# Turned conv output in place, output weights behind it, one SiLU for the samples, and x copies ahead of a mean square

**Trace summary.** The page is one execution under the profiler, slowest core; times in us unless marked ns, Lnnn a source line. Parts: engine busy times, 40 slices in busy tenths (PEclk is TensorE's granted clock), DMA queues, the critical chain, the costliest instruction groups (busy, mean ns, idle before and its releaser), DMA issues.

```text
span 526.5 us, 9172 instructions; the slowest of 8 cores (522.6 to 526.5 us)
## 1 busy us (share of the span) xinstructions
PE 509.1 (97%) x3316; PEld 288.3 (55%) x3316; DVE 299.3 (57%) x629; ACT 176.9 (34%) x261; POOL 91.4 (17%) x121
## 2 busy tenths in 40 slices
PE   7799999999999999999999999998999999999994
PEld 3689445667767777655544455544454444444441
DVE  3344463223585699867588788775575333434443
ACT  3578741111111111153243654456541011111211
POOL 1013221008044080031122201000000000001000
PEclk9899999999999999999999999998999999999999
DMA  8995956708244171440012469999532645445642
GB/s 249 322 336 191 205 114 124 181 2 152 40 82 83 31 139 26 73 90 11 2 52 45 81 116 132 114 109 132 83 44 44 200 153 142 140 129 151 188 148 80
DMA packets 49680, 62.32 MB, mean 118 GB/s; under 512 B 35995, under 2 KB 36363, under 8 KB 49091
## 3 DMA queue, kind: packets, MB, share of 16 engines
q1 hardware_dynamic: 43715, 45.19, 35.3%
q0 software_dynamic: 5632, 16.25, 20.6%
q10 hardware_dynamic: 288, 0.29, 0.2%
HBM read 60.16 MB, written 11.13 MB: 135 GB/s over the span
## 4 chain that ended last, share of the span: by engine, by line
PE 88%; DVE 4%; issue 3%; DMA 2%; ACT 2%; POOL 1%; DVEq 0%; SPq 0%; POOLq 0%; ACTq 0%
PE pp L361 29%; PE pp L406 21%; PE pp L516 21%; PE pp L445 8%; PE pp L419 4%; DMA s_xf<-x 2%; DVE s_smv L909 1%; PE pp L345 1%; PE pp L470 1%; ACT s_sl L699 1%; DVE s_sml L922 1%; ACT s_xT L606 1%; PE pp L327 1%; POOL s_sml L1202 1%; PE pp L399 0%
## 5 line engine op out<-in xcount | busy, mean ns | idle before, releaser
L361 PE MATMUL pp<-s_xT,s_ring 128*128 128x512 bf16 (+2 forms) x1088 | 178.2, 321 | 7.1 <-ACT s_xT L606 4.3
L361 PEld LDWEIGHTS pp<-s_xT,s_ring 128*128 128x128 bf16 x1088 | 93.7, 98 | 86.6 <-issue 10.7
L406 PE MATMUL pp<-s_ring,s_xT 128*128 128x512 bf16 x384 | 85.0, 379 | 0.0
L406 PEld LDWEIGHTS pp<-s_ring,s_xT 128*128 128x128 bf16 x384 | 54.7, 145 | 25.7
L516 PE MATMUL pp<-s_WO,s_mixA 128*128 128x512 bf16 x256 | 60.5, 379 | 0.0
L516 PE MATMUL pp<-s_WO,s_mixB 128*128 128x512 bf16 x256 | 60.5, 379 | 0.0
L632 ACT ACTIVATE s_th<-pp 128x512 f32<-128x512 f32 x32 | 19.1, 598 | 110.6 <-PE pp L406 110.6
L865 DVE SCALAR_TENSOR_TENSOR s_X<-s_th,pp 128x256 bf16<-128x256 f32 x64 | 24.0, 415 | 50.9 <-ACT s_th L632 50.8
L725 ACT ACTIVATE s_yjunk<-s_yb 128x1024 bf16<-128x1024 f32 (+1 forms) x16 | 16.9, 1057 | 89.4 <-DVE s_yb L1044 89.4
L516 PEld LDWEIGHTS pp<-s_WO,s_mixB 128*128 128x128 bf16 x256 | 25.0, 98 | 30.2
L879 DVE TENSOR_SCALAR s_T<-s_Wl,s_M 128x384 bf16<-128x384 bf16 x128 | 41.4, 397 | 0.0
(11 more groups left out here) (121 smaller groups left out, 490.4 us busy)
## 6 DMA issues: line engine op xcount, KB each, us to landing
s_xf<-x SPq DMA_DIRECT2D x16, 512.0 KB, 14.4
s_ring<-w_in POOLq DMA_DIRECT2D x16, 512.0 KB, 6.9
s_yb<-x SPq DMA_DIRECT2D x16, 512.0 KB, 5.4
y<-s_yb SPq DMA_DIRECT2D x15, 512.0 KB, 3.8
s_wst<-w_in SPq DMA_DIRECT2D x4, 1024.0 KB, 15.3
s_WO<-w_out POOLq DMA_DIRECT2D x8, 512.0 KB, 11.0
s_vW<-w_in POOLq DMA_DIRECT2D x4, 512.0 KB, 9.5
s_st<-st SPq DMA_DIRECT2D x4, 480.0 KB, 9.1
```

The source lines that it names most:

```text
L361: ins = pe.matmul(out=bk[:, j * 512:j * 512 + n], lhsT=ring[:, s, k, j * 128:(j + 1) * 128], rhs=xT[:, k, col:col + n], start=(k == 0), st ...
L406: ins = pe.matmul(out=bk[:, j * 512:(j + 1) * 512], lhsT=xT[:, k, 2 * u + j:SEQ:PH], rhs=w, start=(k == 0), stop=(k == 7))
```

**Old kernel.**

| what | before |
|---|---|
| time, median of 3 runs (lowest to highest) | 536.13 us (529.89 to 539.26) |
| the profiled execution's own time | 528.03 us |
| its span, slowest core | 526.5 us |
| TensorE matmul (PE) busy | 509.1 us, 97% |
| VectorE (DVE) busy | 299.3 us, 57% |
| ScalarE (ACT) busy | 176.9 us, 34% |
| GpSimd (POOL) busy | 91.4 us, 17% |
| chain that ended last | PE 88%, DVE 4%, issue 3%, DMA 2%, ACT 2%, POOL 1% |
| mean granted TensorE clock, core 0 and core 7 | 0.998 and 0.991 |

**Computes.**

```python
h = rmsnorm(x, norm_g)
a_val, a_gl, a_gate, b_u, b_v, b_gate = split(h @ w_in, 6)        # 1024 columns each
a_in   = a_val * sigmoid(a_gl)
a_conv = depthwise_conv(concat([conv_buf, a_in]), conv_w) + conv_b  # width 31, causal
a_out  = silu(layernorm(a_conv, a_ln_g, a_ln_b)) * silu(a_gate)
vn     = layernorm(b_v, b_ln_g, b_ln_b)                           # chunks of 128, 8 heads of 128
b_out  = b_u * (tril(w_s) @ vn + b_s) * silu(b_gate)
y      = rmsnorm(x + concat([a_out, b_out]) @ w_out, final_g)
# also out: last 30 rows of a_in, updated conv buffers, last chunk of b_v
```

**Modification.**

- The turned chunk c goes into one place for each half: chunks 0 and 1 into buffers of their own, chunk c from 2 on into Y's chunk c-2. Its transposes wait until those of chunk c-2 have landed, and no longer for a SiLU. Each chunk has one semaphore, and its first SiLU waits for both halves.
- The output weights of parts 6 and 7 are loaded first, once chunks 6 and 7 are turned; part c from 0 to 5 follows after the SiLU of chunk c+2. All stand behind the last two weight loads of the heads.
- The samples' scale and shift move from ScalarE (eight activations that read PSUM) to two VectorE operations into an f32 tile; ScalarE applies one SiLU to it one head later. The PSUM pair is free after VectorE's first operation.
- ScalarE's first copies of turned x come ahead of the mean square of tile 2, and three more warming matmuls stand behind the first gate group.

```diff
@@ -153,7 +153,7 @@
         sel = new("sel", [128, 4, 16], BF16)
         vnT = new("vnT", [128, 8, NS])
         slS = new("slS", [128, 8, NS], BF16)
-        yt = new("yt", [128, 3, 8, 128], BF16)
+        yt = new("yt", [128, 2, 8, 128], BF16)
         smx = new("smx", [128, 51])
         smv = new("smv", [128, 17 * 12 + 17 * 2 + 34])
         sml = new("sml", [128, 16 * 12 + 16 * 2 + 32])
@@ -177,6 +177,7 @@
         Wl = at("Wl", r5 + 12288, [128, 2, NG * LAGS], BF16)
         vW2 = at("vW2", r5 + 18432, [128, 2, 8, 256], BF16)
         cbB = at("cbB", r5 + 26720, [128, D], F32)
+        slf = at("slf", r5 + 24768, [128, 8, NS], F32)
         yt2 = at("yt2", r5 + 28896, [128, 2, 8, 128], BF16)
         w30B = at("w30B", r5 + 22624, [NS, D], F32)
         YS = at("YS", r5 + 26720, [NS, D], BF16)
@@ -214,7 +215,8 @@
         lr, lnb = sml[:, 224:240], sml[:, 240:256]
         yss, yms, yr = smy[:, 0:17], smy[:, 17:34], smy[:, 34:51]
         ylast, yhalf = smy[:, 51:52], smy[:, 52:53]
-        turned = [yt[:, 0], yt[:, 1], yt[:, 2], yt2[:, 0], yt2[:, 1]]
+
+        turned = [[yt[:, j], yt2[:, j]] + [Y[:, c, 8 * j:8 * j + 8, :] for c in range(6)] for j in range(2)]
         pairs = Pairs([es.enter_context(nc.psum_tensor("pp%d" % i, [128, 1024], F32)) for i in range(4)])
 
 
@@ -238,7 +240,7 @@
         d_w30 = sem("d_w30")
         d_cw30 = sem("d_cw30")
         d_tr = [sem("d_tr%d" % i) for i in range(4)]
-        d_yt = [sem("d_yt%d" % i) for i in range(5)]
+        d_yt = [sem("d_yt%d" % i) for i in range(8)]
         d_st = [sem("d_st%d" % i) for i in range(2)]
         d_wo = [sem("d_wo%d" % i) for i in range(8)]
         d_fg = sem("d_fg")
@@ -300,6 +302,7 @@
         dve_sl = sem("dve_sl")
         dve_ma = sem("dve_ma")
         dve_mas = sem("dve_mas")
+        dve_slf = sem("dve_slf")
         dve_os = sem("dve_os")
         dve_ya = sem("dve_ya")
         dve_yh = sem("dve_yh")
@@ -482,7 +485,7 @@
                 ins.then_inc(pe_sc, 1)
 
             def y_transposes_sample():
-                bk = bf16_of(pairs.take(pe, "yts", act_lns, 8))
+                bk = bf16_of(pairs.take(pe, "yts", dve_slf, 1))
                 pe.wait_ge(dve_sl, 5)
                 for c in range(8):
                     ins = pe.transpose(out=bk[:, c * 16:c * 16 + NS], in_=YS[0:NS, c * 128:(c + 1) * 128],
@@ -524,7 +527,7 @@
             x_transposes(0)
             warm(8)
             gate(0, 0)
-            warm(7)
+            warm(10)
             x_transposes(1)
             gate(1, 0)
             gate(0, 1)
@@ -691,21 +694,18 @@
             def ln_silu(i):
 
                 c = i // 2
-                act.wait_ge(d_yt[i % 5], 16 * (i // 5 + 1))
+                act.wait_ge(d_yt[c], 32)
                 if i == 0:
                     act.wait_ge(dve_lt, 2)
                 if i >= 2:
                     act.wait_ge(dve_ma, i - 1)
                 act.activation(out=sl[:, i % 2, :].rearrange("p (b f) -> p b f", f=8),
-                               in_=turned[i % 5].rearrange("p f b -> p b f"), func=AF.Silu, scale=alg[:, c:c + 1],
+                               in_=turned[i % 2][c].rearrange("p f b -> p b f"), func=AF.Silu, scale=alg[:, c:c + 1],
                                bias=alb[:, c:c + 1]).then_inc(act_ln, 1)
 
             def ln_silu_sample():
-                act.wait_ge(pe_yts, 1)
-                bk = bf16_of(pairs.of["yts"])
-                for c in range(8):
-                    act.activation(out=slS[:, c, :], in_=bk[:, c * 16:c * 16 + NS], func=AF.Silu, scale=alg[:, c:c + 1],
-                                   bias=alb[:, c:c + 1]).then_inc(act_lns, 1)
+                act.wait_ge(dve_slf, 2)
+                act.activation(out=slS[:], in_=slf[:], func=AF.Silu).then_inc(act_lns, 1)
 
             def y_square_last():
 
@@ -730,8 +730,8 @@
             act.activation(out=yss[:, 0:1], in_=mhalf[:, 0:1], func=AF.Silu)
             mean_square(0)
             mean_square(1)
+            x_out(0)
             mean_square(2)
-            x_out(0)
             mean_square(3)
             gate(0, 0)
             x_out(1)
@@ -801,12 +801,12 @@
                     if (h, b) in CHUNKS:
                         ln_silu(2 * CHUNKS[h, b])
                         ln_silu(2 * CHUNKS[h, b] + 1)
+                    if h == 5 and b == 2:
+                        ln_silu_sample()
                 head_gate(h, 4)
                 if h == 0:
                     conv_norm(12)
                     conv_norm(13)
-                if h == 4:
-                    ln_silu_sample()
             for n in range(16):
                 y_square(n)
             y_square_last()
@@ -1185,7 +1185,15 @@
                 head_u(h, 4)
                 head_mix(h, 4)
                 if h == 4:
-                    dve.wait_ge(act_lns, 8)
+                    dve.wait_ge(pe_yts, 1)
+                    bk = bf16_of(pairs.of["yts"])
+                    dve.tensor_tensor(out=slf[:], in0=bk[:, 0:128].rearrange("p (c s) -> p c s", s=NS),
+                                      in1=alg.unsqueeze(2).broadcast_to([128, 8, NS]), op=ALU.mult).then_inc(dve_slf, 1)
+                    dve.wait_ge(dve_slf, 1)
+                    dve.tensor_tensor(out=slf[:], in0=slf[:], in1=alb.unsqueeze(2).broadcast_to([128, 8, NS]),
+                                      op=ALU.add).then_inc(dve_slf, 1)
+                if h == 5:
+                    dve.wait_ge(act_lns, 1)
                     dve.tensor_tensor(out=mixA[:, :, SEQ:NTOK], in0=slS[:], in1=mixA[:, :, SEQ:NTOK],
                                       op=ALU.mult).then_inc(dve_mas, 1)
             for n in range(16):
@@ -1230,7 +1238,9 @@
                                    scalar1=0.5, scalar2=None, op0=ALU.mult).then_inc(pool_cs, 1)
 
             def load_out(c):
-                pool.wait_ge(act_ln, 2 * c + 2)
+
+                if c < 6:
+                    pool.wait_ge(act_ln, 2 * c + 6)
                 pool.dma_start(out=WO[:, 2 * c:2 * c + 2, :],
                                in_=wout_d[256 * c:256 * (c + 1), :].rearrange("(k p) n -> p k n",
                                                                               p=128)).then_inc(d_wo[c], 16)
@@ -1301,16 +1311,15 @@
             load_slot(20, 0)
             pool.wait_ge(pe_b, 10)
             load_slot(21, 1)
-            load_out(0)
             pool.wait_ge(dve_sl, 4)
             power(sms[0:NS, 14:15], sms[0:NS, 13:14], NS, 1, pool_s)
             pool.wait_ge(pe_b, 15)
             load_slot(22, 2)
-            load_out(1)
-            load_out(2)
             pool.wait_ge(pe_b, 20)
             load_slot(23, 3)
-            for c in range(3, 8):
+            for c in (6, 7):
+                pool.wait_ge(d_yt[c], 32)
+            for c in (6, 7, 0, 1, 2, 3, 4, 5):
                 load_out(c)
             for n in range(17):
                 P = tile_of(O_ORDER[n])[1]
@@ -1341,14 +1350,15 @@
 
             def transpose_conv_out(i):
 
-                if i < 2:
+                c = i // 2
+                if i == 0:
                     sp.wait_ge(dve_nrm, 8)
                     sp.wait_ge(act_nrm, 8)
-                if i >= 5:
-                    sp.wait_ge(act_ln, i - 4)
-                sp.dma_start_transpose(
-                    out=turned[i % 5],
-                    in_=Y[:, i // 2, 8 * (i % 2):8 * (i % 2) + 8, :].rearrange("p f x -> p (f x)")).then_inc(d_yt[i % 5], 16)
+                if i % 2 == 0 and c >= 2:
+                    sp.wait_ge(d_yt[c - 2], 32)
+                sp.dma_start_transpose(out=turned[i % 2][c],
+                                       in_=Y[:, c, 8 * (i % 2):8 * (i % 2) + 8, :].rearrange("p f x -> p (f x)")).then_inc(
+                    d_yt[c], 16)
 
             def store_rows(c2, j):
                 i = 2 * c2 + j
```

**After the run.** Run time went down by 0.97%.

The changed kernel takes 526.84 us against 532.13 us for the kernel before (medians of 21 executions each, taken on the same chips): the ratio is 0.9903, with a 95% interval of 0.9881 to 0.9924. The forecast was 533.9 us from a base of 536.1 us. The medians differ by 532.13 - 526.84 = 5.3 us, the forecast gain was 2.2 us.

The account below looks back on a forecast made before the run. The prediction took TensorE, busy 97% of the span, to bound the kernel. Only the start counted, 536.1 - 2.2 = 533.9 us, with a range of 527 to 538 us and chance 0.92 of landing within 2%.

Parts of the forecast that it names:

- turning conv output earlier and reordering the output weights frees transfers that TensorE does not wait for: Transposes of conv output and output-weight loads: claimed to lie off TensorE's path, with no gain counted.
- the danger of the change: Chunk's first SiLU needs both transposes: delays for three chunks lose 11 us, about 545 us; chance 0.04 slower by over 2%.
- the same sum: Whole kernel: base 536.1 us less the 2.2 us gain at the start, giving 533.9 us.
- The start: First gate matmuls: x copies ahead of tile 2's mean square start TensorE about 2.5 us earlier; net gain 2.2 us.
- the first gate group might keep its clock: First gate matmuls at the start: TensorE perhaps starts with its clock still up, worth 1.5 us more.
- the limit that was named: Start: the second weight cast follows tile 3's mean square on VectorE, so not all of 3.3 us survives.
- the forecast 19.2 us: Start: the second gate group was put at about 19.2 us instead of 21.43 us, a gain of 2.2 us.
- The samples' SiLU and the gap at head 5: 2.15 us of ScalarE off the path; the 1.82 us TensorE wait and its slow matmuls (8.75 us for 32) stay.

**Why the prediction was wrong.**

**The main cause of the outcome.** The change made the kernel 5.3 us faster (526.84 against 532.13 us), from two causes of like size. With only the turned output in place and the output weights behind it, the kernel took 529.37 us against 533.17 us, ratio 0.9945. The part of that which acts is the loads of output weights: held back until the last transpose had landed, with all else as before, the kernel took 528.99 us, ratio 0.9951, and its executions lay between 528.57 and 529.65 us, where those of before reach from 528.1 us to above 540 us. The other cause is the start: putting it back in the changed kernel cost 2.7 us (529.19 against 526.49 us). The median of before depends on which executions were drawn (532.13, 533.17 and 534.38 us in three sets), so the two parts do not add up exactly to 5.3 us; taken across chips, 532.13 - 529.19 = 2.9 us of it would be the transposes.

**The step that failed: "turning conv output earlier and reordering the output weights frees transfers that TensorE does not wait for".** The forecast put this part at nothing. It was read from one profiled execution in which TensorE indeed did not wait for them. But the loads of output weights ran beside the transposes, and in some executions a transpose came so late that it stopped ScalarE (the SiLU of a chunk of conv output), then VectorE, then TensorE. In the kernel with the new start alone, the profile shows this on one core: ScalarE waited 11.0 us in all for transposes, TensorE 5.3 us at one block behind the longest of these waits, the granted clock was 0.93 in that stretch of 20 us and 0.92 in the next of 25 us, and that core lost about 8 us against its neighbour. The mechanism that I gave as the danger of the change, a chunk SiLU that waits and opens a gap of TensorE, was a fault of the kernel before.

Three signs of it were at hand. The profiled execution, 528.03 us, was faster than all three times beside it (529.89, 536.13 and 539.26 us), so the loss had to be in what that trace does not show. On the slowest core the 16 DMA engines were at least 90% busy in 19 of the 21 slices of 3 us from 308 to 371 us. And on two other cores of that same trace the chunk SiLU did wait for a transpose, 1.1 us and 1.7 us, too short to stop TensorE there.

**The base.** The forecast subtracted from 536.1 us, the median of three executions; over 21 it is 532.1 us. Those 4.0 us are more than half of the distance from 533.9 us to 526.84 us, and the spread that hides in so few executions is the one that the late transposes make. From 532.1 us the same sum gives 529.9 us, still 3.1 us too high; 0.5 us of that is the start.

**The start: right in mechanism, too small by 0.5 us.** Forecast were 2.2 us, measured 2.7 us. The guess that the first gate group might keep its clock was right (1.91 us instead of 3.39 us). So was the limit that was named, the second weight cast on VectorE: on seven of the eight cores after, the second gate group starts behind a wait of 0.37 to 0.59 us that ends at that cast. The size was worked out from one core, whose first group began at 15.80 us. The time is that of the slowest core, and where tile 2 lands latest the old order cost most: on core 5 of the same trace the first group began only at 17.65 us. The latest core began the GLU stage at 90.39 us before (core 5) and at 87.03 us after (core 4), 3.4 us earlier. Two rows of core 5 before, then one of core 4 after:

```profile
17.65 3.19 PE L361 MATMUL pp<-s_xT,s_ring 128*128 128x256 bf16 x16 [3.02 <-ACT s_xT L606]
...
90.39 5.83 PE L406 MATMUL pp<-s_vW,s_xT 128*128 128x512 bf16 x26
...
87.03 9.29 PE L409 MATMUL pp<-s_vW,s_xT 128*128 128x512 bf16 x42
```

On the core from which the size was read, core 7, the second group of the profiled execution after began at 20.30 us and not at the forecast 19.2 us, 1.1 us earlier than the 21.43 us of before. That the total came near is in part luck.

**The samples' SiLU and the gap at head 5: right.** The wait there was 1.82 us before and is 1.91 us after, since it ends at VectorE's product behind the two chunk SiLUs, which stayed. With that part alone the ratio was 0.9982 (0.9938 to 1.0026), so nothing was measured for it.

**What stays open.** Why transposing packets are slow beside the same loads on one core and not on another, no run tells: on core 5 of the kernel before a packet took 28 ns, and a transpose landed after 4.7 us, with six loads of output weights in the same 80 us, where on the core that stalled a packet took 98 ns. Taking the output-weight loads away was enough to end the late transposes. That sharing is possible at all fits the Trainium skill, "DMA: Bandwidth & Descriptors", section "Issuing engines are not separate DMA queues": DMAs that different engines start run on the same 16 DMA engines and interleave. The traces here agree: on core 4 of the kernel before, from 300 to 380 us, GpSimd's loads and SyncE's transposes took 46.1% and 59.6% of the same 16 engines' time, over 100% together, so packets of both were under way at once. On that core a transpose landed after 8.3 us, against 4.2 us in the kernel after.

**What to carry to other kernels.**

When the times of a kernel spread by 2% and the profiled execution is among the fastest, the trace is not evidence that a transfer is off the path. Look on all cores for small waits of any engine on a DMA, and ask what happens when that DMA takes twice as long. A bulk load that is not needed yet belongs behind a chain of small transfers that an in-order engine reads soon; here moving it took one wait. And at a start that waits for a load, put work whose inputs are there ahead of the work that waits, and read the price on the slowest core.

**What the runs showed of the hardware.**

- A DMA transpose from and to on-chip memory (1,056 packets) can suffer from loads beside it: a packet took 25 to 30 ns without output-weight loads; beside them it took 28 ns on one core, 45 ns on another, and 98 ns on the core that stalled. The landing went from 3.3 and 4.2 us to 4.7, 8.3 and 13.2 us.
- A gap of TensorE of the same length is followed by the lower clock in some cases and not in others. After the wait of 1.8 us at head 5, 32 matmuls took 8.75 us in the profiled executions before and after (slowest cores), but 7.07 us behind the same wait of 1.81 us on core 5 of the kernel with the start alone. At the start of the kernel before, 16 matmuls took 1.91 us behind a gap of 2.64 us on core 1, but 3.06 us behind one of 2.46 us on core 6.
